# Expert rows beyond 128 in passes of 32 over four column quarters, placed inside the count tree, with ScalarE gating them in place and more idle transposes before the loop

**Trace summary.** The page is one execution under the profiler, slowest core; times in us unless marked ns, Lnnn a source line. Parts: engine busy times, 40 slices in busy tenths (PEclk is TensorE's granted clock), DMA queues, the critical chain, the costliest instruction groups (busy, mean ns, idle before and its releaser), DMA issues.

```text
span 2689.1 us, 42117 instructions
## 1 busy us (share of the span) xinstructions
PE 2555.5 (95%) x15033; PEld 1983.8 (74%) x15034; DVE 922.9 (34%) x2223; ACT 583.6 (22%) x1099; POOL 357.6 (13%) x526
## 2 busy tenths in 40 slices
PE   7999999999998949999999999999999999999994
PEld 4766677777654748878877787868887887788782
DVE  3553554444321522332322333323223332323332
ACT  4543453433212400110110011111101110011111
POOL 3000000000000240211211121212111111111122
PEclk9999999999999959999999999999999999999997
DMA  5101121010101253996976899979677986877974
GB/s 187 43 18 41 41 58 47 25 45 22 57 0 63 110 181 125 335 320 224 328 246 231 282 331 322 319 274 307 237 258 255 314 309 230 284 255 272 322 261 146
DMA packets 254606, 519.36 MB, mean 193 GB/s; under 512 B 40945, under 2 KB 67281, under 8 KB 254561
## 3 DMA queue, kind: packets, MB, share of 16 engines
q1 hardware_dynamic: 236416, 476.42, 49.8%
q0 software_dynamic: 18144, 42.36, 6.9%
HBM read 489.17 MB, written 44.78 MB: 199 GB/s over the span
## 4 chain that ended last, share of the span: by engine, by line
PE 82%; SPq 10%; issue 4%; DMA 2%; ACT 1%; DVE 1%; POOL 1%; DVEq 0%; POOLq 0%; ACTq 0%
PE PS L986 39%; PE PS L996 16%; SPq L356 9%; PE PS L834 4%; PE PS L693 4%; PE PS L1005 4%; PE PS L970 2%; PE PS L701 2%; PE PS L794 2%; PE PS L784 1%; PE PS L849 1%; PE PS L894 1%; PE PS L652 1%; PE PS L919 1%; PE PS L709 1%
## 5 line engine op out<-in xcount | busy, mean ns | idle before, releaser
L986 PE MATMUL PS<-hT,arena 128*128 128x128 f32 (+2 forms) x8192 | 1051.9, 291 | 14.2 <-issue 14.2
L986 PEld LDWEIGHTS PS<-hT,arena 128*128 128x128 f32 x8192 | 1046.7, 191 | 24.9 <-issue 24.9
L996 PE MATMUL PS<-arena,work 128*128 128x512 f32 x1024 | 450.0, 592 | 0.0
L1236 ACT ACTIVATE hT<-hT 128x192 f32<-128x192 f32 x256 | 92.9, 363 | 1462.3 <-DVE hT L1591 1462.3
L1589 DVE TENSOR_SCALAR hT<-PS,b1T 128x192 f32<-128x192 f32 x256 | 107.0, 418 | 711.9 <-PE PS L986 711.9
L996 PEld LDWEIGHTS PS<-arena,work 128*128 128x128 f32 x1024 | 190.1, 190 | 214.3 <-issue 214.3
L693 PE MATMUL PS<-hT,arena 128*128 128x512 f32 x512 | 221.6, 593 | 5.5 <-DMA arena<-in_w_in 3.7
L693 PEld LDWEIGHTS PS<-hT,arena 128*128 128x128 f32 x512 | 96.6, 190 | 124.9 <-issue 120.6
L578 POOL DMA_INDIRECT total<-hT x32 | 52.0, 1625 | 969.6 <-DVE hT L1611 969.6
L1603 DVE SCALAR_TENSOR_TENSOR hT<-PS,hT 128x512 f32<-128x512 f32 x64 | 48.1, 751 | 344.2 <-PE PS L996 344.2
L701 PEld LDWEIGHTS PS<-arena,hT 128*128 128x128 f32 x1024 | 116.8, 192 | 4.5 <-issue 3.8
(11 more groups left out here) (184 smaller groups left out, 2327.3 us busy)
## 6 DMA issues: line engine op xcount, KB each, us to landing
arena<-in_w SPq DMA_DIRECT2D x128, 2048.0 KB, 12.6
arena<-in_w SPq DMA_DIRECT2D x32, 4096.0 KB, 17.7
work<-in_b SPq DMA_DIRECT2D x32, 512.0 KB, 18.4
arena<-in_w_in SPq DMA_DIRECT2D x24, 512.0 KB, 5.2
work<-na_bias SPq DMA_DIRECT2D x4, 1472.0 KB, 6.1
total<-xres SPq DMA_DIRECT2D x9, 512.0 KB, 3.6
xres<-in_x SPq DMA_DIRECT2D x8, 512.0 KB, 11.8
h_rows<-work SPq DMA_DIRECT2D x8, 512.0 KB, 2.8
```

Source lines behind the costliest of these rows:

```text
L986: last = pe.matmul(bank(m % 2)[:, g * CAP:g * CAP + cols], buf[:, k, g, (m % 4) * P:(m % 4 + 1) * P], xT[:, k, 0:cols], start=(k == 0), st ...
L996: last = pe.matmul(bank(2 + h), actT[:, k, 0:P], wD[:, k, h * HALF:(h + 1) * HALF], start=(k == 0), stop=(k == KF - 1))
L1236: act.activation(ep[:, m % 2, 2, :], ep[:, m % 2, 0, :], ACT.Sigmoid, scale=ALPHA).then_inc(ns["sig"], 1)
```

**Old kernel.**

| | before |
|---|---|
| time, median of 3 runs | 2688.22 us (2687.23 to 2689.35) |
| profiled execution: time, and span in the profile | 2690.88 us, 2689.1 us |
| granted TensorE clock, mean of the span | 0.979 |
| TensorE matmuls busy | 2555.5 us, 95% |
| TensorE weight loads busy | 1983.8 us, 74% |
| VectorE, ScalarE, GpSimd busy | 34%, 22%, 13% |
| DMA queue of the loads, share of 16 engines | 49.8% |

**Task.**

```python
def expert_block(args):
    xb, e = args
    gu = xb @ w1[e] + b1[e]
    gate = jnp.minimum(gu[:, :D_FF], SWIGLU_LIMIT)
    lin = jnp.clip(gu[:, D_FF:], -SWIGLU_LIMIT, SWIGLU_LIMIT)
    act = gate * jax.nn.sigmoid(SWIGLU_ALPHA * gate) * (lin + 1.0)
    return act @ w2[e] + b2[e]

y_pad = lax.map(expert_block, (xin, blk_e)).reshape(P, D)
y = y_pad[dest] * sg[:, None].astype(y_pad.dtype)      # gate of the row
return jax.ops.segment_sum(y, st, num_segments=N)      # added to its token
```

**Change tried.**

`down_rest` goes. Rows beyond 128 are now handled by `down_tail`, 32 rows at a time: for each of the 8 steps of k, four matmuls of 32 rows by 256 columns of w2 go to the four column groups of the array, that is to four partition quarters of PSUM bank 6. An expert with 129 to 160 rows gets one pass, one with 161 to 192 rows gets two. The passes stand inside the branches of the count tree, between `up` and `down`. VectorE now adds b2 in eight moves of 32 x 256 before it moves the main rows, whatever the count, and ScalarE then multiplies these 64 rows by their gates in SBUF, so that only the main rows keep a gated copy of b2. The load of w2 no longer waits for the extra rows. Ahead of the loop, 70 transposes of the identity stand where 12 were.

```diff
-VARIANTS = (P, 160, CAP)
-PRIMED = 8
+PRIMED = 16
+TAIL, PARTS = 32, 4
+PART = D // PARTS
+MOVES = 2 + 2 * PARTS
+WARM = 70
...
-        gated_b2 = c(2 * D, "p (a n) -> p a n", a=2)
+        gated_b2 = c(D)
...
                 load_up(wB, HALF, e + 1, moe["wB_in"])
                 sp_.wait_ge(moe["down"], e * 2 + 2)
-                sp_.wait_ge(moe["extra"], e + 1)
                 load_down(e + 1, moe["wD_in"])
-                sp_.wait_ge(moe["b2_gated"], e * 2 + 2)
+                sp_.wait_ge(moe["by_gate"], e * 2 + 2)
                 load_b2(e + 1, moe["b2_in"])
...
-                pool.wait_ge(ns["y_moved"], (4 * n + 4 if both else 2 * n + 2) + PRIMED)
+                pool.wait_ge(ns["y_moved"], (MOVES * n + MOVES if both else 2 * n + 2) + PRIMED)
+                pool.wait_ge(ns["by_gate"], 2 * n + 2 if both else n + 1)
...
-            for b in range(4):
-                for a in range(3):
-                    pe.transpose(bank(b)[:, a * P:(a + 1) * P], ident[:, :], ident[:, :])
+            for a in range(WARM):
+                pe.transpose(bank(a % 4)[:, 0:P], ident[:, :], ident[:, :])
             pe.wait_ge(route["cnt_made"], 1)
...
-            def down_rest(n):
-
-                pe.wait_ge(moe["y_moved"], n * 4 + PRIMED)
+            def down_tail(n, first):
+
+                pe.wait_ge(moe["wD_in"], n * 16 + 16)
+                pe.wait_ge(moe["y_moved"], n * MOVES - 2 + PRIMED)
                 for k in range(KF):
-                    for h in range(2):
-                        last = pe.matmul(bank(6)[h * CAP2:(h + 1) * CAP2, :], actT[:, k, P:CAP], wD[:, k, h * HALF:(h + 1) * HALF],
+                    pe.wait_ge(moe["act"], n * 8 + k + 1)
+                    for q in range(PARTS):
+                        last = pe.matmul(bank(6)[q * TAIL:(q + 1) * TAIL, (first > P) * PART:((first > P) + 1) * PART],
+                                         actT[:, k, first:first + TAIL], wD[:, k, q * PART:(q + 1) * PART],
                                          start=(k == 0), stop=(k == KF - 1))
-                last.then_inc(moe["extra"], 1)
-
-            def by_count(n, step, some=VARIANTS):
-
-                if len(some) == 1:
-                    step(some[0])
-                    return
-                half = len(some) // 2
-                with pe.If(n <= some[half - 1]):
-                    by_count(n, step, some[:half])
+                return last
+
+            def up_by_count(n, e):
+
+                with pe.If(n <= P):
+                    up(moe, e, P)
+                    pe.sem_inc(moe["extra"], 1)
                     pe.nop()
                 with pe.Else():
-                    by_count(n, step, some[half:])
+                    with pe.If(n <= P + TAIL):
+                        up(moe, e, P + TAIL)
+                        pe.nop()
+                    with pe.Else():
+                        up(moe, e, CAP)
+                        down_tail(e, P + TAIL)
+                        pe.nop()
+                    down_tail(e, P).then_inc(moe["extra"], 1)
                     pe.nop()
 
             pe.wait_ge(final["cleared"], 1)
...
-                by_count(n, lambda cols: up(moe, e, cols))
+                up_by_count(n, e)
                 pe.wait_ge(moe["wD_in"], e * 16 + 16)
                 for h in range(2):
-                    down(moe, e, h, e * 4 + h - 3 + PRIMED)
+                    down(moe, e, h, e * MOVES + h - 1 + PRIMED)
                     for q in (2 * h, 2 * h + 1):
                         x_turn(moe, e + 1, q)
-                with pe.If(n <= P):
-                    pe.sem_inc(moe["extra"], 1)
-                with pe.Else():
-                    down_rest(e)
-                pe.nop()
...
-                for a in range(2 if both else 1):
-                    act.activation(gated_b2[:, a, :], b2row, ACT.Copy, scale=gate_now[:, a:a + 1]).then_inc(ns["b2_gated"], 1)
+                act.wait_ge(ns["y_moved"], (n * MOVES if both else n * 2) + PRIMED)
+                act.activation(gated_b2, b2row, ACT.Copy, scale=gate_now[:, 0:1]).then_inc(ns["by_gate"], 1)
+
+            def gate_tail(n):
+
+                act.wait_ge(moe["y_moved"], n * MOVES + 2 * PARTS + PRIMED)
+                act.activation(ysb[0:CAP2, 1, :], ysb[0:CAP2, 1, :], ACT.Copy, scale=gate_now[0:CAP2, 1:2]).then_inc(moe["by_gate"], 1)
 
             act.wait_ge(final["cleared"], 1)
             with act.Fori(0, E) as e:
                 sigmoids(moe, e)
                 gate_b2(moe, e)
+                gate_tail(e)
...
-            def y_move_rest(n):
+            def y_move_tail(n):
 
                 dve.wait_ge(moe["extra"], n + 1)
-                for h in range(2):
-                    rows, cols = slice(h * CAP2, (h + 1) * CAP2), slice(h * HALF, (h + 1) * HALF)
-                    dve.scalar_tensor_tensor(out=ysb[0:CAP2, 1, cols], in0=bank(6)[rows, :], scalar=gate_now[rows, 1:2],
-                                             in1=gated_b2[rows, 1, cols], op0=ALU.mult, op1=ALU.add).then_inc(moe["y_moved"], 1)
+                dve.wait_ge(moe["b2_in"], n * 16 + 16)
+                for half in range(2):
+                    for q in range(PARTS):
+                        rows, cols = slice(q * TAIL, (q + 1) * TAIL), slice(q * PART, (q + 1) * PART)
+                        dve.tensor_tensor(ysb[half * TAIL:(half + 1) * TAIL, 1, cols], bank(6)[rows, half * PART:(half + 1) * PART],
+                                          b2row[rows, cols], ALU.add).then_inc(moe["y_moved"], 1)
...
                 gate_up(moe, e, e)
-                dve.wait_ge(moe["b2_gated"], e * 2 + 2)
                 dve.wait_ge(moe["rows_free"], e + PRIMED)
+                y_move_tail(e)
+                dve.wait_ge(moe["by_gate"], e * 2 + 1)
                 for h in range(2):
                     y_move(moe, e, h)
                     x_copy(moe, e + 1, (2 * h, 2 * h + 1))
-                y_move_rest(e)
```

More of the change, by code:

```diff
@@ L301, in encoder_layer @@
         moe = stage_sems(sem, "moe", "rows_free gate_rows_in picked wA_in wB_in wD_in gathered x_turned x_copied up gated sig act down "
-                  "extra b2_in b2_gated y_moved named stored")
+                  "extra b2_in by_gate y_moved named stored")
         over = stage_sems(sem, "over", "gate_rows_in picked wA_in wB_in wD_in gathered x_turned x_copied up gated sig act down "
-                  "b2_in b2_gated y_moved named stored idle")
+                  "b2_in by_gate y_moved named stored idle")
         final = stage_sems(sem, "final", "g_in squared rinv scaled stored cleared")
@@ L425, in _ @@
             sp_.dma_start(choice_o[:, :, :], slot_choice[CAP * EC:POSN * EC, :].rearrange("(j p c) o -> p j (c o)", c=EC, p=OVER)).then_inc(route["idx_in"], 16)
-            sp_.dma_start(choice_all[CAP2:P, EC:2 * EC], slot_choice[P * EC:CAP * EC, :].rearrange("(p c) o -> p (c o)", c=EC)).then_inc(route["idx_in"], 16)
             sp_.wait_ge(route["gates_made"], 1)
@@ L437, in _ @@
                 sp_.wait_ge(moe["down"], e * 2 + 2)
-                sp_.wait_ge(moe["extra"], e + 1)
                 load_down(e + 1, moe["wD_in"])
-                sp_.wait_ge(moe["b2_gated"], e * 2 + 2)
+                sp_.wait_ge(moe["by_gate"], e * 2 + 2)
                 load_b2(e + 1, moe["b2_in"])
             sp_.wait_ge(moe["down"], 2 * E)
-            sp_.wait_ge(moe["extra"], E)
-            sp_.wait_ge(moe["y_moved"], 4 * E + PRIMED)
+            sp_.wait_ge(moe["x_turned"], 4 * (E + 1))
+            sp_.wait_ge(moe["y_moved"], MOVES * E + PRIMED)
             most = sp_.value_load(cnt[0:1, E:E + 1], min_val=0, max_val=S)
@@ L589, in gather_gates @@
                 if both:
-                    pool.indirect_dma_start(out=gate_now[:, 1:2], out_offset=None, in_=gate_rows,
-                                            in_offset=bass.IndirectOffsetOnAxis(idx_now[:, 5:6], 0), bounds_check=S * TOPK - 1,
+                    pool.indirect_dma_start(out=gate_now[0:CAP2, 1:2], out_offset=None, in_=gate_rows,
+                                            in_offset=bass.IndirectOffsetOnAxis(idx_now[0:CAP2, 5:6], 0), bounds_check=S * TOPK - 1,
                                             oob_is_err=False).then_inc(ns["gate_rows_in"], 16)
@@ L618, in _ @@
                 name(((P, token_a[:, bass.ds(e + 1, 1)]), (CAP2, token_b[:, bass.ds(e + 1, 1)]),
-                      (P, choice_a[:, bass.ds(e + 1, 1)]), (P, choice_all[:, bass.ds(EC + e + 1, 1)])), moe, e)
+                      (P, choice_a[:, bass.ds(e + 1, 1)]), (CAP2, choice_b[:, bass.ds(e + 1, 1)])), moe, e)
                 carried(pool)
@@ L1040, in _ @@
                 pe.wait_ge(moe["x_copied"], 4 * (E + 1) + PRIMED)
-                pe.wait_ge(moe["y_moved"], 4 * E + PRIMED)
+                pe.wait_ge(moe["y_moved"], MOVES * E + PRIMED)
                 with pe.Fori(0, E) as e:
@@ L1241, in gate_b2 @@
                 act.wait_ge(ns["gate_rows_in"], n * 32 + 32 if both else n * 16 + 16)
```

(23 more changed lines are left out.)

**Predicted.** The prediction took TensorE, never resting in the expert loop, to bound the kernel. 28 us less for eight single passes, 5 back, 2 more saved: stated as about 26 us off, 2662 us, range 2650 to 2682.

**Effect.** New time over old: 0.9905, so faster.

The changed kernel takes 2661.46 us (median of 4 runs, 2657.7 to 2669.43) against 2688.50 us (4 runs of the kernel before, those of the table above among them): ratio 0.9905, 95% interval 0.9893 to 0.9917, or 27.0 us less. The profiled execution took 2669.43 us (span 2667.7 us).

The account below looks back on a forecast made before the run.

Parts of the forecast that it names:

- 28 less 5 plus 2: Sum in us: 28 less for eight single passes, 5 back for overheads, 2 for tail moves and transposes; stated as about 26.
- TensorE bounds the expert loop: Expert loop: TensorE never rests there, so what it is spared there is spared at the end.
- A pass halves if four groups overlap as well as two: Extra rows' w2 multiplication: about 3.5 us a pass, half of 7.02 us; eight experts save 28 us, six nothing.
- The count of records: Pass for the extra rows: records stay 32, so each weight load and matmul has half the time.
- strongest way to the other side: Short matmuls at today's records' rate: 7 us a pass, six experts pay 7 us more, 2730 us; slower given 0.09.
- The allowance of 4 to 6 us: Over 20 passes: 0.2 to 0.3 us each for halved record times and the wait on the last act rows.
- VectorE's narrow moves: Eight for two wide ones, running under the first half of down; the main rows' moves keep their place.
- The end: After the last expert: one round of tail moves leaves the path, 1 to 2 us less.
- The transposes: Ahead of the loop: the added ones fill a wait and were given 0 to 2 us.
- The wait ahead of the first up: TensorE stands 13.55 us before its first up; no matter of its clock, so it stays.

**Why the prediction was right, and where its terms were not.**

The prediction said 26 us less, to 2662 us, and the kernel took 27.0 us less, 2661.46 us. (Its terms as written, 28 less 5 plus 2, make 25.) How near it came is in part luck, as 4 and 5 show; that the gain comes from the shorter pass is not. The main cause is the pass of 32 rows through four column groups at once in place of one of 64 rows through two: with the wide pass put back alone the kernel took 2687.8 us against 2688.8 us before the change, no difference (ratio 0.9996, 0.9987 to 1.0006), where the changed kernel took 2663.0 us on the same chip.

1. TensorE bounds the expert loop, and what it is spared there is spared at the end: right. The eight single passes gave 27.4 us of chain, and the spans differ by that amount once the other terms below are added.

2. A pass halves if four groups overlap as well as two: right. A pass took 3.59 us where it took 7.02 us, and the experts that need two took 7.04 us. Keeping two groups and taking 32 rows left the pass at 6.99 us and the kernel at 2688.4 us, against 2687.6 us for the kernel before beside it, so the rows are not what is paid for; the streamed columns for each group are. The Trainium skill ("TensorE: Matmul & The Clock Gate", Part 3: Packing small matmuls — row/col tiling) says that outputs at different 32-partition slices of PSUM run concurrently, each in its own column group. The trace agrees: 64 records in 3.59 us, where 32 took 7.02 us.

3. The count of records was wrong. The prediction said that a pass keeps 32 records; it has 64 (8 steps, 4 groups, 2 records each), so each weight load and matmul has a quarter of the old time, not half. It did no harm: a weight load of 32 columns lasted 110 ns where one of 64 lasted 137 ns, and they overlap, so that 3.59 us went to 64 records, 56 ns each. The prediction's strongest way to the other side, a pass held up by the rate of the records, was priced with the same wrong count: 7 us a pass and 2730 us in all. At the old 7.02 us for 32 records, 64 would have taken 14 us. Nothing of the kind came.

4. The allowance of 4 to 6 us for overheads of the passes and a wait on the last activation was mis-sized: 3.59 is 0.08 us above half of 7.02, and 7.04 is 0.02 us above 7.02, in all 8 x 0.08 + 6 x 0.02 = 0.8 us. No pass waited for the last activation in a way that the chain shows.

5. A term was missing, and it hid the error of the fourth. In the two profiled executions of the changed kernel TensorE stopped at the first expert that takes the one-pass branch, behind `up`: for 5.9 us in one and 5.1 us in the other, and with the clock granted lower for the records that were left (0.50 and 0.65) this cost 9.2 and 7.2 us. Those two executions were 21.4 and 26.4 us shorter than the profiled one of the kernel before; whether the faster ones without a profile stopped too is not known. So 26 us was met partly by two errors that cancel. No data was being waited for: the longer part of the stop stood after 20 of the 64 records, in the middle of a step, where the program has no wait. Each part ended 1.4 to 1.8 us after a packet of instructions had landed, the first with little on the DMA engines (share 0.05 as the packet came, 0.35 in the stop), the second with them full of weights (1.05). With 12 idle transposes in place of 70, less code before the loop and the same data, this stop was gone and one of 2.22 us appeared in another expert, 1.6 us behind such a packet. The three kernels that keep two column groups (the one before, the one with the wide pass put back, and the one with 32 rows in two groups) have no packet from 1060 to 2600 us and no stop. That makes late instruction packets the likely cause. It is not shown outright, since most of the packets in the loop (7 of nine in the changed kernel) ended no such stop. The Trainium skill ("Runtime: NRT & Kernel Launch", Instruction fetch mechanics) says that a taken branch to code outside the fetched window waits until a DMA has brought it. The first part of the stop, right behind the branches of the count tree, agrees with that (1.35 and 1.24 us); the second stands in code without a branch and took 4.59 and 3.81 us.

6. VectorE's narrow moves cost nothing where they are: right. They are 107.2 us of work, where the two wide ones of each expert took 64 x 0.75 = 48 us, and they run under the first half of `down`; in the loop no wait of TensorE is put down to them. What the prediction did not price is that this is what the new place is for. With the same narrow passes at the end of each expert's body the kernel took 2670.5 us, 7.5 us more, though the intervals of the two ratios overlap: the way from the last matmul to the adding was 5.68 us in place of 1.68 us, and TensorE waited 3.7 us in nine short pieces at the heads of later ups. With the wide pass the new place, ScalarE's gating and the 70 transposes together made no difference.

7. The end: 1 to 2 us forecast, 0.87 us of turns off the path and 0.70 us less from the last matmul to the adding, 1.6 us, found. The transposes: 0 to 2 us forecast. The wait ahead of the first up stayed (13.33 us for 13.55 us), as said. The first up itself took 43.27 us where it had taken 44.74 us, but 44.4, 44.7 and 44.4 us in the profiles of the three other kernels with 70 transposes. In the time nothing can be seen of them: 2662.75 us with 12 transposes, 2662.99 us with 70. The stops of the two differ, so a gain of 1 or 2 us could hide behind them.

**What to carry to other kernels.**

If a matmul's stationary side has only 32 rows, spread the streamed columns over four column groups: here four times 256 columns took 3.59 us, where twice 512 took 7.02 us, and fewer rows in the same two groups saved next to nothing (6.99 us). VectorE's pieces become small and many, so put the pass where another stretch of TensorE work follows that hides them, and look at what stands behind the very last one. When a branch tree in a loop grows, look in the profile for instruction packets inside the loop and for idle time that no engine and no load ends, or that the profile puts down to an engine which the program does not wait for there.

**What the runs showed of the hardware beyond that.**

The same 20 records stood before the second part of the stop in both profiles of one code, while 58 fewer transposes ahead of the loop raised the instruction packets inside it from 9 to 44, and only one of the 44 ended a stop of over 1 us. With the narrow passes at the end of the body there were nine packets again, and the stop was 1.6 us, ahead of `down` at the same expert. Why the code's position changes the number so much stays open.

The added transposes raised the clock. The changed kernel's windows while it runs the idle transposes, from 972.65 us on, against those of the kernel with 12, for the same stretch (columns as above; the last three are clock, DMA share and GB/s):

```profile
975.00:980.00 5.00, 5.00 (x46) 5.00 (x45) 0.32 (x1) 0.00 (x0) 0.00 (x0) 0.95 0.32 33
980.00:985.00 5.00, 1.89 (x18) 1.65 (x16) 0.00 (x0) 0.00 (x0) 1.91 (x4) 1.00 0.05 5
```

```profile
975.00:980.00 5.00, 0.00 (x0) 0.00 (x0) 0.32 (x1) 0.00 (x0) 0.36 (x2) 0.50 0.29 28
```

With the transposes the granted clock goes to 1.00 (2.4 GHz); with 12 of them TensorE is idle in this window and the clock stays at 0.50 (1.2 GHz). The kernel with the wide pass put back, also with 70, shows it best. From 974.4 us, when its last other matmuls have ended, it runs nothing but transposes, and the clock is still low in the first of its windows and full in the second:

```profile
975.00:980.00 5.00, 5.00 (x26) 5.00 (x25) 0.37 (x2) 0.00 (x0) 0.74 (x1) 0.51 0.20 27
980.00:985.00 5.00, 4.82 (x44) 4.58 (x42) 0.32 (x1) 0.00 (x0) 0.58 (x3) 1.00 0.13 6
```

The Trainium skill ("TensorE: Matmul & The Clock Gate", Part 4: PE-mode transpose) says that transposes do not count as busy for the clock gate in the same way; for these f32 transposes the measurement, 0.51 and then 1.00 under transposes alone, says otherwise. TensorE idles again for 13.3 us before the first up, and this up still took 1.5 us less in the profile of the change (0.63 granted in its first window, where the kernel with 12 transposes had 0.50; the changed kernel first):

```profile
1006.00:1011.00 5.00, 4.21 (x17) 4.22 (x18) 0.00 (x0) 0.00 (x0) 0.00 (x0) 0.63 0.02 5
```

```profile
1004.00:1009.00 5.00, 4.99 (x16) 5.00 (x17) 0.00 (x0) 0.00 (x0) 0.00 (x0) 0.50 0.03 7
```

The first up was short (43.27 and 43.48 us) in both profiles of the changed kernel, but 44.36 to 44.66 us in the three others that also ran 70 transposes, so that the 1.5 us can't be put down to them.
